# Transposing the normalised x by DMA instead of TensorE in a hybrid conv/RG-LRU block

## What was changed

For tiles 2 to 7 the items T issue no TensorE transposes. With the first T item of a tile, SyncE's queue gets four transposing transfers, one for each block of 128 rows, from `xn` straight into `hT`. Each T item then has two ScalarE instructions that apply scale and shift to `hT` in place; each of them waits for all four transfers. Tiles 0 and 1 are as before.

```diff
@@ -528,9 +528,32 @@
+    hTs = [[S.buf(f"hs{h}{s}") for s in range(4)] for h in range(2)]
+
+    def turn(i):
+        h = i % 2
+        xn_, xnB = xn_of(i)
+        free = set()
+        for b in [hTB[h]]:
+            free.update(b.r)
+            free.add(b.w)
+        for s in range(4):
+            o = S.dma("sp", (lambda e, s=s: e.dma_start_transpose(out=hT[h][:, :, s * 128:(s + 1) * 128], in_=xn_[s])),
+                      reads=xnB[s], writes=[hTs[h][s]], nbytes=1 << 18)
+            o.order |= free
+
     def it_T(i, q):
         b = i // 4
         h = i % 2
+        if i >= 2:
+            if q == 0:
+                turn(i)
+            for kc in (2 * q, 2 * q + 1):
+                act((lambda e, kc=kc: e.activation(out=hT[h][:, kc, :], in_=hT[h][:, kc, :], func=AF.Identity,
+                                                   scale=prm[:, Q_G + 8 * b + kc:Q_G + 8 * b + kc + 1],
+                                                   bias=prm[:, Q_SH + 8 * b + kc:Q_SH + 8 * b + kc + 1])),
+                    hTs[h] + [adaB[q]], [hTB[h]], 2)
+            return
 
         def tr(e):
             for kl in range(2):
```

## The computation

```python
D_MODEL = 1024; BATCH = 16; SEQ = 2048; SC_W = 1024; RG_W = 1280; RG_HEADS = 16

h = _rmsnorm(x, g_norm) * (1.0 + scale[:, None, :]) + shift[:, None, :]   # shift, scale, gate from c
z = h @ w_in                                            # (B, S, 4*1024 + 2*1280 + 2*1024)
sc_b, sc_c, sc_v, sc_g, rg_v, rg_g, m_a, m_b = jnp.split(z, split_idx, axis=-1)
u = _causal_dwconv(sc_c * sc_v, sc_conv_w, sc_conv_b)   # 3 taps
y_a = (sc_b * u * jax.nn.silu(sc_g)) @ sc_w_out
v = _causal_dwconv(rg_v, rg_conv_w, rg_conv_b)          # 4 taps
y_rg = _rg_lru(v, rg_w_a, rg_b_a, rg_w_x, rg_b_x, rg_lambda)   # two gates per head, linear recurrence
y_b = (y_rg * jax.nn.silu(rg_g)) @ rg_w_out
merged = jax.nn.sigmoid(m_a + b_merge[0]) * y_a + jax.nn.sigmoid(m_b + b_merge[1]) * y_b
out = _rmsnorm(x + gate[:, None, :] * (merged @ w_out), g_final)
```

## The kernel as it stood

| | before |
|---|---|
| time, median of 3 runs | 1497.06 us (1496.49 to 1667.88) |
| the profiled execution | 1498.57 us |
| its span, slowest core | 1496.9 us (cores 1480.3 to 1496.9) |
| TensorE busy | 1408.2 us, 94% |
| VectorE / ScalarE / GpSimd busy | 69% / 59% / 20% |
| chain that ended last | TensorE 88%, DMA 8%; `pst` L539 1%, `hT_s` L545 0% |
| DMA queues, share of 16 engines | SyncE's 43.0%, GpSimd's 17.9% |

### Profiler output for the unedited kernel

One profiled execution on the slowest core, in us unless ns is written; L12 is line 12 of the kernel. 1 busy time (PEld: TensorE's weight loads), 2 busy tenths in 40 slices (PEclk: granted clock), 3 DMA queues, 4 the chain that ended last, 5 costly groups with the idle time before them and its releaser, 6 DMA issues.

```text
span 1496.9 us, 22872 instructions; the slowest of 8 cores (1480.3 to 1496.9 us)
## 1 busy us (share of the span) xinstructions
PE 1408.2 (94%) x6620; PEld 641.3 (43%) x6752; DVE 1026.8 (69%) x1531; ACT 885.4 (59%) x1321; POOL 296.3 (20%) x548
## 2 busy tenths in 40 slices
PE   1489999998999999999999999999999999999996
PEld 1244444434444444444444444444444444444442
DVE  2156987865687866877577865878668875777514
ACT  3335887863688347864488446873478645873211
POOL 2011222331132102220022101221112201221113
PEclk9899999999999999999999999999999999999998
DMA  9999869889789653446434553455534464345621
GB/s 175 218 221 202 220 119 176 141 201 232 199 181 296 215 179 143 147 167 224 150 121 171 205 190 118 146 199 189 182 117 172 158 213 156 135 142 168 189 80 71
DMA packets 47417, 259.27 MB, mean 173 GB/s; under 512 B 4800, under 2 KB 4928, under 8 KB 27584
## 3 DMA queue, kind: packets, MB, share of 16 engines
q1 hardware_dynamic: 36720, 216.64, 43.0%
q0 software_dynamic: 10576, 41.16, 17.9%
HBM read 259.62 MB, written 39.32 MB: 200 GB/s over the span
## 4 chain that ended last, share of the span: by engine, by line
PE 88%; DMA 8%; issue 1%; DVE 1%; ACT 1%; POOL 0%; DVEq 0%; SPq 0%; ACTq 0%; POOLq 0%
PE bank L558 60%; PE bank L735 9%; PE bank L727 7%; PE bank L770 6%; PE bank L666 5%; DMA ring_s<-wada 3%; DMA ring_s<-wm 2%; DMA xb_s<-x 2%; PE pst L539 1%; DMA out<-vbuf_s 1%; PE bank L802 0%; PE bank L927 0%; ACT hT_s L545 0%; DVE vbuf_s L776 0%; POOL stat_s L521 0%
## 5 line engine op out<-in xcount | busy, mean ns | idle before, releaser
L558 PE MATMUL bank<-hT_s,ring_s 128*128 128x512 bf16 x4007 | 900.2, 379 | 13.8 <-DVE vbuf_s L776 8.2
L558 PEld LDWEIGHTS bank<-hT_s,ring_s 128*128 128x128 bf16 x4096 | 398.4, 98 | 486.6 <-issue 13.5
L632 DVE SCALAR_TENSOR_TENSOR vbuf_s<-rbuf_s,cst_s,vbuf_s 128x512 f32<-128x512 f32 x240 | 178.9, 747 | 71.8 <-POOL rbuf_s L629 60.2
L746 POOL TENSOR_TENSOR merged_s<-ubuf_s,gbuf_s 128x512 bf16<-128x512 f32 x64 | 100.2, 1565 | 268.5 <-DVE gbuf_s L744 266.7
L735 PE MATMUL bank<-prg_s,ring_s 128*128 128x512 bf16 x623 | 147.0, 379 | 0.9
L577 ACT ACTIVATE pbuf_s<-bank 128x512 f32<-128x512 f32 x64 | 38.3, 598 | 167.8 <-PE bank L558 167.1
L770 PE MATMUL bank<-wout_s,merged_s 128*128 128x512 bf16 x474 | 108.2, 379 | 0.5
L698 DVE TENSOR_TENSOR_SCAN trb_s<-ab_s,hst_s,tib_s 128x512 f32<-128x512 f32 x80 | 105.4, 1326 | 0.8 <-DVE cmb_s L641 0.3
L727 PE MATMUL bank<-pa_s,ring_s 128*128 128x512 bf16 x443 | 105.2, 379 | 0.3
L628 ACT ACTIVATE vbuf_s<-bank,cst_s 128x512 f32<-128x512 f32 x80 | 61.8, 774 | 57.3 <-PE bank L558 57.3
L735 PEld LDWEIGHTS bank<-prg_s,ring_s 128*128 128x128 bf16 x640 | 62.7, 98 | 75.5
(11 more groups left out here) (122 smaller groups left out, 1747.4 us busy)
## 6 DMA issues: line engine op xcount, KB each, us to landing
ring_s<-wsc SPq DMA_DIRECT2D x85, 1024.0 KB, 5.8
ring_s<-wsc SPq DMA_DIRECT2D x48, 1088.0 KB, 5.6
xb_s<-x SPq DMA_DIRECT2D x64, 512.0 KB, 6.6
ring_s<-wm POOLq DMA_DIRECT2D x16, 1088.0 KB, 14.0
out<-vbuf_s SPq DMA_DIRECT2D x30, 512.0 KB, 6.2
wsc<-ring_s SPq DMA_DIRECT2D x8, 1088.0 KB, 7.8
ring_s<-wall POOLq DMA_DIRECT2D x8, 1024.0 KB, 46.6
wsc<-ring_s SPq DMA_DIRECT2D x8, 1024.0 KB, 12.4
```

The source lines that it names most:

```text
L558: ins = e.matmul(bk[:, :], lhsT=w[:, o:o + 128], rhs=hT[h][:, kc, :], start=(kc == 0), stop=(kc == 7))
L632: dve((lambda e, t=t, w=w: e.scalar_tensor_tensor(out=v_, in0=rb_[:, t:t + TT], scalar=w, in1=v_, op0=ALU.mult, op1=ALU.add)), [rbB_, vB_, ...
L746: pool(lambda e: e.tensor_tensor(out=merged[:, j, :], in0=ga_[:], in1=gb_[:], op=ALU.add), [gaB_, gbB_], [mergedB[j]] + ([lentB[1]] if i = ...
```

## Measured

Run time stayed within half a per cent, down by 0.35%.

The changed kernel takes 1492.38 us (median of 7 runs), the kernel before on the same chip 1498.47 us: a ratio of 0.9965, with a 95% interval of 0.9952 to 0.9978. The change gains 0.35%, some 5 us, where 10 were forecast. The ratio leaves out disturbed executions, such as the 1667.88 us in the table of before.

A forecast was written before the change was run, and what follows sets the result against it. TensorE was taken to bound the steady tiles. From 1497 us, 14.6 us came off for 24 groups of transposes and 4 us were added for tile 2, giving about 1487 us, between 1479 and 1560.

The forecast's parts named there:

- TensorE sets the end in the steady tiles: Steady tiles: TensorE busy 19.89 of every 20 us, so work leaving its queue shortens the program by its own length.
- the transfers hide there: Steady tiles: a tile's four transfers land within about 10 us, some 45 us of matmuls before need; no waits.
- the price of a group of transposes: Tiles 2 to 7, TensorE: 24 groups removed at 0.61 us each, 14.6 us, a ceiling of 1%.
- plus 4 for tile 2: Tile 2's transfers meet DMA engines 0.99 busy, where TensorE already loses 8.22 us; 4 us taken off the gain.
- The rival that I named: Six tiles: 12 us transfers hold the queue 48 us, ring covers 35; about 1560 us; slower by over 2%: 0.32.

## Looking back

### Why the prediction was half right: the gain is whole in five tiles and in part lost in one

**The main cause of the outcome.** The change takes transposes off TensorE, and in the five steady tiles all of that is gained: 173.8 us a tile became 172.0, 8.9 us in all. Part of it is lost in the one stage where tile 2's hT is made (it runs from tile 0's output projection of the recurrent mixer to tile 1's). That stage grew from 141.9 to 149.1 us on average over the cores, and from 147.6 to 151.5 on the slowest core, which sets the time; 8.9 less 3.9 is the measured gain of 5 us. In that stage the DMA engines are about 1.0 busy already, and the four transposing transfers, which take 7.3 us of all 16 engines counted by their packets, come on top. The stores of tile 0's first output rows land later for it, the first 28.9 instead of 22.6 us after the first matmul of tile 0's last projection, the second 40.5 instead of 34.8; the buffer that VectorE needs for the next rows comes free with them, and TensorE's banks with VectorE. With tile 2 alone back on TensorE the kernel took 1483.24 us against 1494.68 before, 0.69% faster, and the stage was 141.8 us again.

**Right: TensorE sets the end in the steady tiles, and the transfers hide there.** I expected them to land long before they are needed, about 45 us ahead of the next tile's first matmul. In tiles 3 to 7 the last one landed 46 to 57 us before ScalarE took up the first result of the tile that needs it, and in no steady tile does TensorE wait for `hT`, though the issue of a transfer holds SyncE's queue 1.24 us in the median of tiles 4 to 7, where a plain issue takes 0.33.

**Wrong size: the price of a group of transposes.** The sum was 1497 less 14.6 for the transposes, plus 4 for tile 2. For a group I took 0.61 us, the busy time of its eight matmuls in the timeline, with 0.67 us to the next start beside it, and 24 x 0.61 = 14.6 us. A group cost 0.45 us, since four of them make up the 1.8 us by which a steady tile shrank: 24 x 0.45 is 10.8 us. The timeline gave the 0.61 because the end of a matmul is modelled and overlaps the start of the next group, and the 0.67 because the group behind had 15 of 16 records. Two groups of known and complete counts would have told: in the kernel before, the groups of transposes that were followed by 16 complete matmuls had 0.45 us to the next start.

**Wrong size: tile 2.** I saw the full DMA engines and the wait for the output rows, and took 4 us off the gain. The stage grew and did not gain the 1.8 us of its own four groups: 7.2 and 1.8, 9.0 us, on average over the cores, and 3.9 and 1.8, 5.7 us, on the slowest core. With the measured terms of the slowest core the sum is -10.8 + 5.7, the 5 us that were measured, so that the group price is the larger error for the time (3.8 us), and tile 2 the smaller one (1.7 us; 5.0 us on average over the cores). From the first matmul of tile 0's last projection on, again on average, TensorE's waits grew by 5.0 us (4.9 to 9.9) and its busy time by 3.1 without the transposes, as the granted clock was at 1.2 GHz for 11.1 us of that stretch instead of 2.6; less 1.8 us of transposes, that is the 6.3 us by which it grew. The step that failed was to price the DMA load by what TensorE had waited before, and not by what the load adds to the stores that TensorE already waited for.

**The rival that I named did not happen.** It had transfers of 12 us each drain the weight ring in every tile, and 1560 us. Tile 2's last transfer did land 18 us after its issue on the slowest core, and its issue held SyncE's queue 12.17 us; in tile 3 one held it 9.04 us. But no steady tile lost anything.

**What the delay is not.** In tile 2's stage ScalarE waits 10.84 us for the last transfer with needed work behind it, and the wait looks like the cause. With only ScalarE's order changed, its wait fell to 0.86 us and the first store was issued 11.8 us after the first matmul of tile 0's last projection, as in the kernel before and 5.8 us earlier than in the changed kernel; it still landed at 29.0, and the time was 0.9964 of before, as for the changed kernel at 0.9965. SyncE's queue, which the last transfer held, is no explanation of that store either, since it was out in time. In the other direction, the kernel before with eight plain copies of 256 KB that nothing waits for, at the places of the four transfers, took 1.0029 of its time; the first store landed at 31.1 us and the stretch grew by 3.4 us. With plain copies in place of all the transposing transfers the stage was 144.7 us.

**Full DMA engines are not enough.** During tile 3's transfers the DMA engines were as full as during tile 2's (1.06 and 1.05 busy on average over the cores) and ScalarE waited 12.1 us on the slowest core, yet TensorE was busy all the time there. What tile 2's stage has besides is a wait of TensorE for stores, 4.9 us before the change: there three of the four blocks of output rows follow one another without a break (in the changed kernel 48 matmuls in 10.52 us), while in the steady tiles other work stands between them and TensorE waits for no store. That this order of the items is the reason was not tried by itself.

**What stays open.** The load explains the sign and most of the size, not each tenth: eight plain copies, with 5.5 us of DMA engine time against 7.3, delayed the first store more than the four transposing transfers did (31.1 against 28.9 us) and the second less (38.3 against 40.5), and the order in which DMA queues serve several transfers was not tried by itself.

**A stated figure beside the measurement.** The Trainium skill, in "Advanced Engine Details and Errata", section "X-Bar Transpose (TRN2)", says that transposing DMAs are as fast as regular ones, at 350 to 400 GB/s. The traces differ: the 24 transfers of 6.3 MB took 39.2 us of all 16 engines, about 160 GB/s, where plain copies of the same bytes took 17.7 us. By this statement of the Trainium skill tile 2's four would have been priced as plain copies, by estimate 2.8 us instead of the 7.3 measured.

### What to carry to other kernels

Price a removed group by the distance between starts in a stretch whose counts are complete, or by the period of a whole tile, not by its busy time. Work that moves to DMA was free here where the engines had slack (0.5 to 0.6 busy before the change), and even where they were full, as long as the engine that sets the end waited for no transfer; it cost time in the one stage where full engines meet such a wait. Look for that stage, and leave the old way there: doing so here doubled the gain, from 0.35% to 0.69%. A long wait on an engine ahead of the one that sets the end is only a candidate: take it away alone, and see whether the same buffer comes free earlier.

### What the runs showed of the hardware

A transposing transfer of 256 KB from SBUF to SBUF went out in packets of 256 bytes, and 24 of them took 2.2 times the DMA engine time of plain copies of the same bytes (39.2 against 17.7 us of all 16 engines). Its issue held SyncE's queue 1.24 us in the median in tiles 4 to 7, where the DMA engines were 0.77 to 0.80 busy while a tile's transfers were under way, and up to 9.04 us in tile 3 and 12.17 us in tile 2, where they were full. Plain issues of the same run took 0.33 us in the median, and rarely up to 3.84.

With the DMA engines about full in tile 2's stage, the first store of 512 KB took 10.6 us to land on average over the cores of the kernel before, and 17.2 us where the four transposing transfers stood ahead of it and it was issued at the same place. In the next three tiles of the kernel before, stores took 3.2 to 6.2 us.
